# Retention and feed-forwards: activations transposed by DMA from SBUF to SBUF, norm vectors applied with tokens on partitions

**Profiler page.** One profiled execution on the slowest core, in us unless ns is written; L12 is line 12 of the kernel. 1 busy time (PEld: TensorE's weight loads), 2 busy tenths in 40 slices (PEclk: granted clock), 3 DMA queues, 4 the chain that ended last, 5 costly groups with the idle time before them and its releaser, 6 DMA issues. The chain is left out here.

```text
span 4126.3 us, 84848 instructions; the slowest of 8 cores (4107.6 to 4126.3 us)
## 1 busy us (share of the span) xinstructions
PE 3833.7 (93%) x31984; PEld 2572.9 (62%) x31984; DVE 1691.2 (41%) x2499; ACT 1498.4 (36%) x3114; POOL 537.5 (13%) x508
## 2 busy tenths in 40 slices
PE   3999999999949999999993899999993999999999
PEld 2666666666627777777771455555552777777776
DVE  0555555555522222222222666666661222222222
ACT  1444444444422222222221566666661222222221
POOL 2222222222200000000002222222220000000000
PEclk8999999999979999999996999999996999999999
DMA  9455444554151110111004011111106011101110
GB/s 167 71 91 87 77 81 77 91 90 77 38 179 47 42 42 27 37 42 42 27 27 153 32 42 36 38 42 42 42 22 199 27 37 42 42 27 37 42 42 22
DMA packets 107718, 250.21 MB, mean 61 GB/s; under 512 B 8128, under 2 KB 52160, under 8 KB 105024
## 3 DMA queue, kind: packets, MB, share of 16 engines
q0 software_dynamic: 25856, 59.77, 11.9%
q1 hardware_dynamic: 48160, 142.01, 9.8%
q10 hardware_dynamic: 33312, 42.99, 3.5%
HBM read 237.42 MB, written 110.10 MB: 84 GB/s over the span
## 5 line engine op out<-in xcount | busy, mean ns | idle before, releaser
L272 PE MATMUL r_P<-r_win,r_h 128*128 128x512 bf16 x2048 | 493.1, 385 | 33.6 <-DMA r_win<-a_w_in 33.6
L758 ACT ACTIVATE fb_sg<-fb_ps_g 128x256 f32<-128x256 f32 x352 | 135.2, 384 | 708.8 <-PE fb_ps_g L703 703.4
L758 ACT ACTIVATE fa_sg<-fa_ps_g 128x256 f32<-128x256 f32 x352 | 135.2, 384 | 708.1 <-PE fa_ps_g L703 702.4
L703 PE MATMUL fb_ps_g<-fb_h,fb_wwgu 128*128 128x256 bf16 x2816 | 366.6, 273 | 1.6 <-DVE fb_h L778 1.6
L703 PE MATMUL fa_ps_g<-fa_h,fa_wwgu 128*128 128x256 bf16 x2816 | 366.6, 273 | 1.6 <-DVE fa_h L778 1.6
L710 PE MATMUL fb_ps_u<-fb_h,fb_wwgu 128*128 128x256 bf16 x2816 | 366.1, 273 | 0.0
L710 PE MATMUL fa_ps_u<-fa_h,fa_wwgu 128*128 128x256 bf16 x2816 | 365.8, 273 | 0.0
L272 PEld LDWEIGHTS r_P<-r_win,r_h 128*128 128x128 bf16 x2048 | 196.8, 99 | 252.2 <-issue 45.8
L794 DVE TENSOR_TENSOR fb_a<-fb_sg,fb_ps_u 128x256 bf16<-128x256 f32 x352 | 148.3, 421 | 466.2 <-PE fb_ps_u L710 466.2
L794 DVE TENSOR_TENSOR fa_a<-fa_sg,fa_ps_u 128x256 bf16<-128x256 f32 x352 | 148.2, 421 | 466.0 <-PE fa_ps_u L710 466.0
L722 PE MATMUL fa_ps_o<-fa_wwd,fa_a 128*128 128x512 bf16 x1408 | 311.4, 379 | 0.0
(11 more groups left out here) (136 smaller groups left out, 5043.2 us busy)
## 6 DMA issues: line engine op xcount, KB each, us to landing
r_x<-x SPq DMA_DIRECT2D x32, 512.0 KB, 4.2
x<-r_x SPq DMA_DIRECT2D x32, 512.0 KB, 11.9
fa_x<-x SPq DMA_DIRECT2D x16, 1024.0 KB, 6.0
x<-fa_x SPq DMA_DIRECT2D x32, 512.0 KB, 2.6
a_x<-x SPq DMA_DIRECT2D x32, 512.0 KB, 3.3
x<-a_x SPq DMA_DIRECT2D x32, 512.0 KB, 2.8
fb_x<-x SPq DMA_DIRECT2D x16, 1024.0 KB, 6.2
out<-fb_x SPq DMA_DIRECT2D x32, 512.0 KB, 2.6
```

Of the source, the lines that this page charges most:

```text
L272: i = e.matmul(P[bank][:], h[m % 2][:, c, :], w.t[:, c, col:col + 512], start=c == 0, stop=c == KC - 1)
L703: i = e.matmul(ps_g[hc % 2][:], wgu.t[:, c, hc * 128:(hc + 1) * 128], h[:, c, :], start=c == 0, stop=c == KC - 1)
L758: e.activation(sg[hc % 2][:], ps_g[hc % 2][:], AF.Silu).then_inc(sg_ok, 1)
```

**Timings so far.**

| what | value |
|---|---|
| device time, median of 3 (lowest to highest) | 4129.43 us (4127.93 to 4130.09) |
| the profiled execution's own time | 4127.85 us |
| its span on the slowest core (all cores) | 4126.3 us (4107.6 to 4126.3) |
| PE matmul busy | 3833.7 us, 93% of the span |
| DVE / ACT / GpSimd busy | 1691.2 / 1498.4 / 537.5 us |
| PE busy, 0 to 60 us | 16.85 us, DMA share 1.04 |
| PE busy, 60 to 1330 us (retention) | 1191.92 us, granted clock 0.97, DMA share 0.49 |
| PE busy, 3300 to 4100 us (in `fb_`) | 800.00 us of 800, granted clock 1.00, DMA share 0.10 |

**Reference program.**

```python
# x: (8, 4096, 1024) f32; matmuls in bf16 with f32 accumulation
def rmsnorm(x, g): return x * rsqrt(mean(x * x) + 1e-6) * g

# layer A
h = rmsnorm(x, a_norm_g)
q, k, v, g = split(h @ w_in)                 # 1024, 1024, 2048, 2048 columns
q, k = rope(q), rope(k) / 16                 # 4 heads of 256; v has 4 heads of 512
o = (q k^T * decay) v + (q * q_dec) state    # per chunk; state = state * s_dec + (k * k_dec)^T v
y = silu(g) * rmsnorm(o, gn_g)               # norm per head, gn_g over 2048 columns
x = x + y @ w_o
x = x + (silu(h2 @ w_gate) * (h2 @ w_up)) @ w_down   # h2 = rmsnorm(x, a_ffn_norm_g)
# shared K/V, layer B: banded attention with 16 heads (not touched here), then
x = x + (silu(h3 @ w_gate) * (h3 @ w_up)) @ w_down   # h3 = rmsnorm(x, b_ffn_norm_g)
```

**Modification.** The turns of x (retention and both feed-forwards) and of y (retention) leave PE. SyncE issues a DMA transpose from SBUF to SBUF for each: one of 128x1024 bf16 for a block of x, two for a block of y, straight into `h` and `yT`. The copy out of PSUM goes away with them. The norm's vector `g` is now stored as 128 equal rows of 1024, and one DVE instruction multiplies x by the row's factor and by `g` ahead of the transpose; in retention this takes the place of a GpSimd instruction. `gn_g` is multiplied into the rows of `w_o` once, by DVE in step 0. The turns of k in retention and all of attention stay. The banks of the retention units follow a new order, the scratch outputs of two squares now lie in `y` and `kd`, and each stage loads x before its constants.

```diff
--- retention
-    g = mem.sb("g", [128, KC], F32)
+    g = mem.sb("g", [128, D], F32)
...
         e.wait_ge(consts_in, NCONST)
-        e.wait_ge(xn_ok, 1)
-        turn_h(1)
...
                     if hd == 0:
-                        e.wait_ge(h_ok, m + 1)
+                        e.wait_ge(h_ok, 16 * (m + 1))
...
                 features(0, m, 1)
                 e.wait_ge(rt_ok, 4 * m + 1)
                 tokens(1, m, GOFF + 512, g_mm)
-            if b >= 0:
-                if m < NB:
-                    e.wait_ge(g_ok, 4 * m + 1)
-                else:
-                    e.wait_ge(x_ok, 2 * b)
-                e.wait_ge(y_ok, 4 * b + 2)
-                turn_y(2, b, 0)
-            if m < NB:
+                e.wait_ge(g_ok, 4 * m + 1)
+                features(2, m, 2)
                 e.wait_ge(rt_ok, 4 * m + 2)
-                features(0, m, 2)
+                tokens(0, m, GOFF + 1024, g_mm)
                 e.wait_ge(g_ok, 4 * m + 2)
-                tokens(1, m, GOFF + 1024, g_mm)
-            if b >= 0:
-                e.wait_ge(yT_ok, 2 * b + 1)
-                e.wait_ge(y_ok, 4 * b + 4)
-                turn_y(2, b, 1)
-            if m < NB:
+                features(1, m, 3)
                 e.wait_ge(rt_ok, 4 * m + 3)
-                features(0, m, 3)
-            if c < NB:
-                e.wait_ge(g_ok, 4 * m + 3)
-                e.wait_ge(xn_ok, c + 1)
-                turn_h(1)
-            if m < NB:
-                if b >= 0:
-                    e.wait_ge(yT_ok, 2 * b + 2)
-                else:
-                    e.wait_ge(g_ok, 4 * m + 1)
                 tokens(2, m, GOFF + 1536, g_mm)
             if b >= 0:
-                e.wait_ge(yT_ok, 2 * b + 2)
+                if b == 0:
+                    e.wait_ge(wo_ok, 1)
                 if m < NB:
-                    e.wait_ge(rt_ok, 4 * m + 4)
+                    e.wait_ge(g_ok, 4 * m + 3)
+                else:
+                    e.wait_ge(x_ok, 2 * (b - 1) + 1)
+                e.wait_ge(yT_ok, 32 * (b + 1))
                 project(0, 0)
...
+        def scaled(c):
+            e.wait_ge(frs_ok, 2 * c + 2)
+            if c > 0:
+                e.wait_ge(h_ok, 16 * c)
+            e.scalar_tensor_tensor(xn[:], xs[c % NX][:], frs[c % 2][:, 0:1], g[:], ALU.mult, ALU.mult).then_inc(xn_ok, 1)
...
+            if b == 0:
+                e.wait_ge(wo.ready(0), 16)
+                e.wait_ge(wo.ready(1), 16)
+                for c in range(16):
+                    i = e.tensor_scalar(wo.t[:, c, :], wo.t[:, c, :], gnl[:, c:c + 1], None, ALU.mult)
+                i.then_inc(wo_ok, 1)
+            if s + 3 < NB:
+                scaled(s + 3)
...
+        def turn_h(c):
+            e.wait_ge(xn_ok, c + 1)
+            if c >= 2:
+                e.wait_ge(g_mm, 4 * (c - 2) + 4)
+            e.dma_start_transpose(out=h[c % 2][:], in_=xn[:]).then_inc(h_ok, 16)
+
+        def turn_y(b, half):
+            e.wait_ge(y_ok, 4 * b + 2 * half + 2)
+            if b > 0:
+                e.wait_ge(w_mm, 2 * b)
+            e.dma_start_transpose(out=yT[:, half * 8:half * 8 + 8, :], in_=y[:, half * 1024:(half + 1) * 1024]).then_inc(yT_ok, 16)
...
         for b in range(NB):
             if b + 2 < NB:
+                turn_h(b + 2)
                 load_cs(b + 2)
+            turn_y(b, 0)
+            turn_y(b, 1)
             e.wait_ge(x_ok, 2 * b + 2)
             e.dma_start(out=x1_v[b], in_=xs[b % NX][:]).then_inc(x_saved[b % NX], 16)
--- feed-forward
         for t in range(NT):
-            e.wait_ge(h_ok, 2 * t + 2)
+            e.wait_ge(h_ok, 32 * (t + 1))
...
-                if k < 2 and t + 1 < NT:
-                    turn(t + 1, k)
...
             for sub in range(NSUB):
-                e.tensor_scalar(xn[:, sub, :], xs[t % 2][:, sub, :], rstd[:, sub:sub + 1], None, ALU.mult).then_inc(xn_ok, 1)
+                e.scalar_tensor_tensor(xn[:, sub, :], xs[t % 2][:, sub, :], rstd[:, sub:sub + 1], g[:], ALU.mult,
+                                       ALU.mult).then_inc(xn_ok, 1)
...
+        def turn_h(t, sub):
+            e.wait_ge(xn_ok, 2 * t + sub + 1)
+            if t > 0:
+                e.wait_ge(u_mm, HC * t)
+            e.dma_start_transpose(out=h[:, :, sub * 128:(sub + 1) * 128], in_=xn[:, sub, :]).then_inc(h_ok, 16)
...
         for t in range(NT):
             if t + 1 < NT:
                 load(t + 1)
+                for sub in range(NSUB):
+                    turn_h(t + 1, sub)
             for sub in range(NSUB):
                 e.wait_ge(x_ok, 4 * t + 2 * sub + 2)
                 e.dma_start(out=xout_v[2 * t + sub], in_=xs[t % 2][:, sub, :]).then_inc(x_saved[t % 2], 16)
```

More of the change, by code:

```diff
@@ L185, in phase_ret @@
     cs = [mem.sb("cs%d" % i, [128, 2, 128], F32) for i in range(2)]
-    junkx = mem.sb("junkx", [128, D], BF16)
-    junko = mem.sb("junko", [128, 512], BF16)
     fss = [mem.sb("fss%d" % i, [128, 1], F32) for i in range(2)]
@@ L220, in phase_ret @@
     cs_in = [sems("cs_in%d" % i) for i in range(2)]
-    h_tr, v_mm, g_mm, qk_mm, y_tr, w_mm, kt_tr, sc_mm, o_mm, st_mm = (
-        sems(n) for n in ("h_tr", "v_mm", "g_mm", "qk_mm", "y_tr", "w_mm", "kt_tr", "sc_mm", "o_mm", "st_mm"))
+    h_ok, yT_ok = sems("h_ok"), sems("yT_ok")
+    v_mm, g_mm, qk_mm, w_mm, kt_tr, sc_mm, o_mm, st_mm = (
+        sems(n) for n in ("v_mm", "g_mm", "qk_mm", "w_mm", "kt_tr", "sc_mm", "o_mm", "st_mm"))
     v_ok, g_ok, kd_ok, sq_ok, ln_ok, fac_ok, fss_ok, frs_ok = (
         sems(n) for n in ("v_ok", "g_ok", "kd_ok", "sq_ok", "ln_ok", "fac_ok", "fss_ok", "frs_ok"))
-    warm_ok, rt_ok, yT_ok, h_ok, x_ok, ST_ok, st_ok, y_ok = (
-        sems(n) for n in ("warm_ok", "rt_ok", "yT_ok", "h_ok", "x_ok", "ST_ok", "st_ok", "y_ok"))
-    rot_ok, xn_ok = sems("rot_ok"), sems("xn_ok")
+    warm_ok, wo_ok, rt_ok, xn_ok, x_ok, ST_ok, st_ok, y_ok = (
+        sems(n) for n in ("warm_ok", "wo_ok", "rt_ok", "xn_ok", "x_ok", "ST_ok", "st_ok", "y_ok"))
+    rot_ok = sems("rot_ok")
     x_v = x_d.rearrange("(n p) d -> n p d", p=128)
@@ L282, in features @@
             i.then_inc(qk_mm, 1)
[L284 to L295, removed]
         def turn_k(bank):
@@ L312, in project @@
         def project(bank, half):
-            once.weights(wo, half * 512)
             for c in range(16):
@@ L318, in pe @@
         e.wait_ge(consts_in, NCONST)
-        e.wait_ge(xn_ok, 1)
-        turn_h(1)
         for s in range(-1, NB):
-            b, m, c = s, s + 1, s + 2
+            b, m = s, s + 1
             for hd in range(RH):
@@ L333, in pe @@
                         elif b == 0:
-                            e.wait_ge(rt_ok, 4)
+                            e.wait_ge(g_ok, 3)
                     if hd == 1 and b >= 0:
@@ L353, in pe @@
                 tokens(1, m, GOFF + 512, g_mm)
-            if b >= 0:
-                if m < NB:
-                    e.wait_ge(g_ok, 4 * m + 1)
-                else:
-                    e.wait_ge(x_ok, 2 * b)
-                e.wait_ge(y_ok, 4 * b + 2)
-                turn_y(2, b, 0)
-            if m < NB:
+                e.wait_ge(g_ok, 4 * m + 1)
+                features(2, m, 2)
                 e.wait_ge(rt_ok, 4 * m + 2)
-                features(0, m, 2)
+                tokens(0, m, GOFF + 1024, g_mm)
                 e.wait_ge(g_ok, 4 * m + 2)
-                tokens(1, m, GOFF + 1024, g_mm)
-            if b >= 0:
-                e.wait_ge(yT_ok, 2 * b + 1)
-                e.wait_ge(y_ok, 4 * b + 4)
-                turn_y(2, b, 1)
-            if m < NB:
-                e.wait_ge(rt_ok, 4 * m + 3)
-                features(0, m, 3)
-            if c < NB:
-                e.wait_ge(g_ok, 4 * m + 3)
-                e.wait_ge(xn_ok, c + 1)
-                turn_h(1)
-            if m < NB:
-                if b >= 0:
-                    e.wait_ge(yT_ok, 2 * b + 2)
-                else:
-                    e.wait_ge(g_ok, 4 * m + 1)
+                features(1, m, 3)
+                e.wait_ge(rt_ok, 4 * m + 3)
                 tokens(2, m, GOFF + 1536, g_mm)
             if b >= 0:
-                e.wait_ge(yT_ok, 2 * b + 2)
+                if b == 0:
+                    e.wait_ge(wo_ok, 1)
                 if m < NB:
-                    e.wait_ge(rt_ok, 4 * m + 4)
+                    e.wait_ge(g_ok, 4 * m + 3)
+                else:
+                    e.wait_ge(x_ok, 2 * (b - 1) + 1)
+                e.wait_ge(yT_ok, 32 * (b + 1))
                 project(0, 0)
             if m < NB:
[L389 to L392, removed]
                 e.wait_ge(rot_ok, 4 * m + 4)
@@ L398, in pe @@
                     e.wait_ge(g_ok, 4 * m + 4)
+                else:
+                    e.wait_ge(x_ok, 2 * (b - 1) + 2)
                 project(2, 1)
@@ L406, in head_square @@
                 e.wait_ge(sq_ok, K)
-            e.activation(junko[:], pO[hd % 2][:], AF.Square, scale=dec[:, hd:hd + 1], accum_out=ssq[hd][:]).then_inc(sq_ok, 1)
+            if b > 0 and hd % 2 == 0:
```

(71 more changed lines are left out.)

**Outcome.** The kernel now needs 0.88% more time.

The changed kernel is slower: ratio to the kernel before 1.0088, 95% interval 1.0055 to 1.012. Its undisturbed executions took 4155.90, 4168.31 and 4171.65 us, those of the kernel before 4127.93 to 4130.09 us.

What follows compares the result with a forecast made beforehand. PE was taken to set the end, so work leaving its queue shortens the run unless new waits arise: 4129 - 70 + 9 + 6 = 4074 us, range 4058 to 4215 us.

Steps and rivals of the forecast that it cites:

- the transposes must hide, and I take the hidden case: Retention and feed-forwards: transposes land within 14 and some 16 us of slack, so PE never waits; time 4074 us, faster 0.62.
- the sum of 4074 us: Whole kernel: 4129 us less 70 us of PE turns, plus 9 us for w_o and 6 us at stage starts.
- 14 us of slack: Retention step: last y comes about 3 us after 729.1, its projection would start near 746, leaving 14 us for transposes.
- The opposite case: Each transpose occupies DMA engines 10 us; 30 feed-forward tiles wait 4 to 5 us, retention gain lost; about 4210 us, slower 0.34.
- The gain from PE: Retention and feed-forwards: 160 turns leave PE, 96 and 64, each displacing 0.44 us, so 70 us go.
- the scaling of w_o: Retention step 0: DVE multiplies 16 pieces by gn_g at 0.71 us each, about 11 us, some 9 us stalling PE.
- The starts of the stages: Starts of three stages: a DMA's latency paid twice in place of turn and copy, about 2 us each, 6 us in all.

**Why the prediction was wrong: the transposes hide in the mean and not in the worst step.**

**Main cause.** Forecast was 4074 us, 1.3% faster; measured was 0.9% slower. The main cause is bursts on the DMA engines, made longer by SyncE's order. GpSimd's copies that rewrite weights leave two at a time in some steps, up to 1408 KB each. The store of x then lands after 21 us, SyncE waits for it before a load, and the transposes of y stand behind that load; then they land late themselves. On the slowest core PE waited 72.7 us in four steps for this (86.5 us less 13.8 us of the last block), and retention took 1113.3 us from its first to its last scores; in the kernel without such waits it takes 1032.8 us (both edits below, mean of the cores). These 80 us are most of the 94 us between the forecast and the median of 4168 us.

Four runs show the cause. With the copies moved behind retention no core waited for a transpose inside it, and the stretch took 1032 to 1035 us. Moving only the load behind the transposes brought the ratio from 1.0088 to 0.9945 and the waits, mean of the cores, from 45.9 to 8.7 us; spreading only the copies brought 0.9931 and 6.7 us; with both edits no core waited inside retention. Each edit alone removes most of the waits, so neither part is the cause alone: the late store needs the copies, and the order of the queue turns it into a late transpose. How long a transpose then takes to land beside a copy is a third part: spreading the copies left two waits of 22.2 and 23.5 us, on two cores, with transposes that left within 3 us of their y.

**The step that failed: "the transposes must hide, and I take the hidden case".** In the sum of 4074 us the waits of PE for a transpose inside retention stood at nothing; they were 18.1 to 72.7 us per core. The prediction compared a mean: 14 us of slack in a retention step with DMA engines half busy and a median landing of 11.9 us for a store. It never asked what the DMA engines do in a burst, or what stands ahead of a transpose in its queue. The median transpose of y did land in 4.3 us, well inside the slack. On the slowest core four steps in 32 had no slack left, and in one that was followed through the delay was 14 us before issue (y ready at 256.7, issue at 270.9) and up to 19 us after it. The numbers were in reach: in the kernel before a copy of 1408 KB took a median of 17.8 us to land, and SyncE, which issues a store and then waits for that store, already waited up to 22.8 us for it.

**The opposite case was named with the wrong mechanism.** The prediction's path to a slower kernel was a transpose that needs 10 us of the DMA engines, and feed-forward tiles that wait 4 to 5 us each. No feed-forward tile after the first waited, on any core: a transpose of 128x1024 lands 3.1 us after issue there, and two fit easily in 16 us. All waits for a transpose but those at the starts of stages lay in retention. That the measured 4168 us lies inside the range of 4058 to 4215 us is luck: the range reached so far for a mechanism that did not occur. Nor does its upper end follow from its own words: 4074 and about 140 us make 4214, while the retention gain that was said to be lost too, 96 turns at 0.44 us or 42 us, is not in it.

The Trainium skill, page "VectorE: DVE Perf Modes", section "The three transpose paths", gives 1309 ns for a 128x128 block by DMA. In the trace eight such blocks in one instruction land in 3.1 us, so that figure does not add up to 8 x 1.3 us.

**The gain from PE was right.** 160 turns at 0.44 us were to give 70 us. An undisturbed retention step went from 34.41 to 33.08 us, three turns at 0.44 us, and each feed-forward lost 13.4 us of 14 forecast. Without the waits the stretch from first to last scores went from 1063.3 to 1032.8 us (mean of the cores): 30 us, where three turns in each of 31 steps give 41 us and the scaling of w_o was to cost 9.

**The scaling of w_o was close, in part by luck.** PE waited 7.7 us for it, forecast was 9. The 16 pieces took DVE 0.47 us each and not 0.71, about 7 us in all and not 11, and none of it was hidden, where 2 us were to be.

**The starts of the stages were sized too small.** Forecast was 6 us in all. With the load moved and the copies spread, where no wait is left inside retention, the stretches at the ends and starts of stages are longer by 2.3 (first block), 7.1 (last block of retention), 6.6 (first feed-forward), 0.9 (attention) and 5.7 us (second feed-forward): 22.6 us, mean of the cores. Attention itself takes 3.0 us more; why was not followed. This is why even the kernel with no wait inside retention took 4096 to 4099 us and not 4074: retention and the two feed-forwards gained 57 us, the rest took back 26 of them. In the chain at the start of the second feed-forward, before, one turn and its copy took 2.5 us (the second turn starts at 3184.93, the first at 3182.44):

```profile
3181.55 1.42 DVE L772 TENSOR_SCALAR fb_xn<-fb_x,fb_rstd 128x1024 bf16<-128x1024 f32 x2
3182.44 1.01 PE L689 MATMUL fb_ps_x<-fb_identb,fb_xn 128*128 128x128 bf16 x8 [62.63 <-DVE fb_xn L772]
...
3187.52 1.86 PE L703 MATMUL fb_ps_g<-fb_h,fb_wwgu 128*128 128x256 bf16 x8 [1.58 <-DVE fb_h L778]
```

After, in the changed kernel on its slowest core:

```profile
3228.90 2.48 DVE L729 SCALAR_TENSOR_TENSOR fb_xn<-fb_x,fb_rstd,fb_g 128x1024 bf16<-128x1024 f32 x2
...
3230.26 5.90 SPq L763 DMA_TRANSPOSE fb_h<-fb_xn  x2
...
3242.11 1.87 PE L662 MATMUL fb_ps_g<-fb_h,fb_wwgu 128*128 128x256 bf16 x8 [68.68 <-DMA fb_h<-fb_xn]
```

From the start of xn, the normed x, to the first matmul it takes 13.2 us in place of 6.0. One microsecond of it is DVE's multiplication, now also by `g` (2.48 us for two in place of 1.42). A start is also where the weights arrive, and the two transposes land after 10.2 us (median) there. And the end of retention was left out of the sum altogether: the last block has no other block's projections to hide the transposes behind, the next stage's weights are loading (the two transposes land after 11.7 us in the kernel with both edits, core 7), and PE waits 11 to 15 us for them on every core.

**The clock.** After the 19 us of standing still, PE ran at a lower clock for a while. Windows of the changed kernel around the wait (stretch, its length, busy time of PE, PEld, DVE, ACT and POOL, granted clock, DMA share, GB/s):

```profile
250.00:272.00 22.00, 20.41 (x190) 12.96 (x188) 10.20 (x14) 9.72 (x22) 6.00 (x9) 1.00 0.93 143
272.00:290.00 18.00, 0.28 (x1) 0.14 (x2) 1.28 (x1) 0.00 (x0) 0.11 (x1) 0.53 0.91 110
290.00:312.00 22.00, 22.00 (x125) 10.81 (x124) 9.95 (x11) 11.00 (x27) 0.00 (x0) 0.92 0.30 79
```

1.00 is the upper of the clock's two levels, 2.4 GHz; 0.53, while PE stood, is close to the lower, 1.2 GHz. The 16 matmuls of the projection that had waited took 5.53 us in place of 3.62, so this wait costs about 2 us more than its length, some 10%. A like rate comes out between variants: with the load moved, 17.9 us of waits inside retention on core 0 went with a stretch of 1053.0 us; without copies, none with 1033.4 us on the same core.

**What stays open.** Inside a burst a transpose that was issued almost in time was late too: with the copies spread two of them landed 31.3 and 32.6 us after their issue. The Trainium skill, page "DMA: Bandwidth & Descriptors", section "Queues, rings and completion order", says that a DMA engine takes turns between its queues packet by packet. The trace is in line with it and does not test it: around the disturbed step (236 to 292 us) the copies are 432 packets of about 10 KB each, which took 67.3% of the engines' time, while the transposes are made of small packets (those under 512 B rise from 8128 to 176416 in a run). That the size of the packets is the reason was not tried. Nor was it tried what decides which copies do harm. In the changed kernel only pairs of 2 x 1408 KB were followed by waits, never the six smaller pairs; with the copies spread two of that size, 11 us apart, were enough on two cores, the first of them leaving between the transposes of y.

**What to carry to other kernels.**

Before an operation moves from an engine onto a DMA queue that had only slack traffic, read that queue as an engine: what it waits for in order, and how late its transfers land in the worst step, not in the median. A load that waits for the store just issued in the same queue is harmless until something urgent stands behind it; let it wait for a store one step older. Count the stage's first and last pieces separately: they have nothing to hide a DMA behind, and here they took back 23 of the 57 us that the change gained between them.

**What the runs showed of the hardware.**

A DMA transpose of 128x1024 bf16 from SBUF to SBUF lands 3.1 us after its issue on quiet engines (the feed-forwards) and 4.3 us in the median of a stage at a DMA share of 0.59 (retention, slowest core). Beside copies of 1408 KB it lands late: 9.5 and 17.3 us in one step of the changed kernel, 25.5 us with the load moved, 31.3 and 32.6 us with the copies spread. While copies run, the issue itself stretches: 10.46 us for a single transpose on SyncE, where a quiet one takes 1.2 us. DMA work at that moment delays everything behind it in SyncE's order, plain loads of 64 KB included (15.2 and 10.3 us to land, 4 us in the median).
